# Routing of a mixture of experts from unscaled rows, first expert's rows selected on chip

### Which function is being tuned?

```python
def layer_norm(x, g, b):
    mu = jnp.mean(x, -1, keepdims=True); xc = x - mu
    return xc * lax.rsqrt(jnp.mean(xc * xc, -1, keepdims=True) + 1e-5) * g + b

# layer 1: token mixer = conv_module (ends in y = silu(c) @ w2 + b2)
x = layer_norm(alpha * x + conv_module(x, ...), ln_mix_g[1], ln_mix_b[1])
f = moe_swiglu(x, ...)
x = layer_norm(alpha * x + f, ln_ffn_g[1], ln_ffn_b[1])

def moe_swiglu(x, router, wg, wu, wd):          # D 1024, F 2816, 8 experts
    logits = x @ router                         # router (1024, 8)
    top_v, top_i = lax.top_k(logits, 2)
    probs = softmax(top_v)
    gate = sum(one_hot(top_i, 8) * probs[..., None], axis=1)
    for e in range(8):
        y += gate[:, e:e+1] * ((silu(x @ wg[e]) * (x @ wu[e])) @ wd[e])
    return y
```

### What does the change do?

The router's weights are multiplied by the norm's gain beforehand and the shift's part of the logits is computed once (`base`). The router then reads the centred, unscaled rows, in four groups of 32 columns of TensorE, and the inverse deviation is applied to each row's logits. The row-major copies are made from centred rows times gain, scaled by the row's inverse deviation on leaving PSUM; they lack the shift, which is added for the first expert with its bias, and for the rest by VectorE in the first expert's time, with a shift row loaded for it. The first expert's rows are selected from SBUF by f32 matmuls with a selection matrix and not fetched from DRAM; the prefetching indirect DMA ahead of it is gone. The storing of the rows and of the scaled residual sums comes later. Five expert tiles (before three) are split ahead of the gap. Filler matmuls are fewer, some of them 512 columns wide. Finding the other experts' rows, and counting, stand behind the first expert's first gate product.

```diff
+        sel_first = area("sel_first", [P, 3, P], F32, M0 + 18432)
         acc = area("acc", [P, 3, D], F32, M0 + 24576)
-        logits_t = area("logits_t", [E, NM], F32, M0 + 24576)
+        logits_t = area("logits_t", [P, NM], F32, M0 + 24576)
...
-        X_JOBS = [(i, half) for i in range(3) for half in range(2)]
+        X_JOBS = [(i, half) for half in range(2) for i in range(3)]
...
+        W2_SPLITS = ((T_W2 + 2,), (T_W2 + 3, T_MOE), (T_MOE + 1, T_MOE + 2), (T_MOE + 3, T_MOE + 4))
+        assert NW2 == len(W2_SPLITS)
+        ZG_ACT = 4
...
+                    sp.wait_ge(rows_added, i + 1)
+                    sp.dma_start(rows_dram[P * i:P * i + n, :], acc[0:n, i, :]).then_inc(rows_stored, 16)
...
+            def store_sums():
                 for i in range(3):
                     n = OUT_ROWS[i]
-                    sp.wait_ge(acc_ready, 2 * i + 2)
-                    sp.dma_start(sums_dram[P * i:P * i + n, :], acc[0:n, i, :]).then_inc(sums_stored, 16)
-                sp.dma_start(sums_dram[NM:NM + P, :], acc[:, 0, :]).then_inc(sums_stored, 16)
+                    sp.wait_ge(acc_ready, i + 1)
+                    sp.dma_start(sums_dram[P * i:P * i + n, :], xn[0:n, i, :]).then_inc(sums_stored, 16)
+                sp.dma_start(sums_dram[NM:NM + P, :], xn[:, 0, :]).then_inc(sums_stored, 16)
...
                         if j == RAW:
+                            sp.wait_ge(sel_ready, 2)
+                            sp.dma_start(shift_row[:], ln_mix_b[1, :].partition_broadcast(P)).then_inc(shift_landed, 16)
+                        elif j == 24:
                             store_rows()
+                        elif j == TE:
+                            store_sums()
...
             act.wait_ge(u_stored, 16 * (1 + ST_))
             split_x(2)
-            for i in range(NW2 + 1):
+            for i in range(NW2 + AHEAD - 2):
                 hi(T_W2 + 2 + i)
-            norm(3, ACT.Exp)
+            z, n, g, b = norms[3]
+            preload(ACT.Sqrt)
             for c in range(KC):
-                act.wait_ge(yg_done, KC * 3 + c + 1)
-                act.activation(norms[3][0](c), norms[3][0](c), ACT.Identity,
-                               bias=v(norms[3][3] + c)).then_inc(y_done, 1)
-
+                act.wait_ge(xc_done, KC * 3 + c + 1)
+                act.activation(sq[:, c, 0:n], z(c), ACT.Square).then_inc(sq_done, 1)
+            for c in range(ZG_ACT):
+                act.mul(cacc[:, c, :], z(c), v(g + c)).then_inc(zg_a, 1)
+            act.wait_ge(var_done, 4)
+            act.activation(rs[:, 0:n], ps[1][:, 0:n], ACT.Sqrt, bias=eps[:, 0:1]).then_inc(std_done, 1)
+            preload(ACT.Exp)
+
+            act.wait_ge(rs_ready, 2)
             for k, (i, half) in enumerate(X_JOBS):
                 n = OUT_ROWS[i]
                 act.wait_ge(turned, T_XJ + k + 1)
                 cols = slice(half * HALF, (half + 1) * HALF)
-                act.copy(xn[0:n, i, cols], ps[(3 + k) % 8][0:n, :]).then_inc(rows_copied, 1)
+                act.activation(xn[0:n, i, cols], ps[(3 + k) % 8][0:n, :], ACT.Copy,
+                               scale=rs_tok[0:n, i:i + 1]).then_inc(rows_copied, 1)
             act.wait_ge(gap_ready, 1)
             act.activation(prob[:, :, 1:2], prob[:, :, 0:1], ACT.Exp).then_inc(exp_done, 1)
+            act.wait_ge(rows_copied, len(X_JOBS))
             preload(ACT.Silu)
-            for k, (i, half) in enumerate(X_JOBS):
-                n = OUT_ROWS[i]
-                act.mul(acc[0:n, i, half * HALF:(half + 1) * HALF], ps[(3 + k) % 8][0:n, :],
-                        ALPHA).then_inc(acc_ready, 1)
...
+            def first_rows(half):
+
+                act.wait_ge(gathered, half + 1)
+                for c in range(4):
+                    f = 4 * half + c
+                    last = act.activation(xg_hi[:, f, :], ps[1 + half][:, c * P:(c + 1) * P], ACT.Identity,
+                                          bias=v(V_MB + KC + f))
+                last.then_inc(xg_hi_done, 1)
+
+            def residual_rows(i):
+
+                n = OUT_ROWS[i]
+                act.wait_ge(rows_added, i + 1)
+                act.mul(xn[0:n, i, :], acc[0:n, i, :], ALPHA).then_inc(acc_ready, 1)
...
+                if L == 3:
+                    fill(1, 512, 2)
...
-                keep_busy(KEEP_BUSY, 3 if L == 0 else 7)
+                if L == 3:
+                    pe.wait_ge(router_ready, 4)
+                    for c in range(KC):
+                        q = 32 * (c % 4)
+                        last = pe.matmul(ps[2][q:q + 32, 0:NM], router_wide[:, c, :], z(c),
+                                         start=(c < 4), stop=(c >= 4))
+                        if c >= 4:
+                            last.then_inc(routed, 1)
+                    return
+                if L == 1:
+                    pe.wait_ge(router_ready, 2)
+                    for c in range(KC):
+                        last = pe.matmul(ps[7][:, BASE:BASE + E], mean_mat[:], offset[:, c, :],
+                                         start=(c == 0), stop=(c == KC - 1))
+                    last.then_inc(base_done, 1)
+                keep_busy(KEEP_BUSY if L != 1 else 6, (3, 6, 7, 7)[L])
...
-            pe.wait_ge(router_landed, 16)
-            pe.wait_ge(z_done, Z_BEFORE[3] + KC)
-            for c in range(KC):
-                pe.wait_ge(y_done, KC + c + 1)
-                last = pe.matmul(ps[0][0:E, 0:NM], router[:, c, :], zT[:, c, META:NT],
-                                 start=(c == 0), stop=(c == KC - 1))
-            last.then_inc(routed, 1)
+            pe.wait_ge(std_done, 4)
+            for t in range(3):
+                m = OUT_ROWS[t]
+                last = pe.transpose(ps[1][0:m, t * P:(t + 1) * P], rs[:, P * t:P * t + m], ident[:])
+            last.then_inc(std_turned, 1)
             for k, (i, half) in enumerate(X_JOBS):
-                if k == 1:
-
+                if half == 0:
+                    pe.wait_ge(zg_a, min(4, ZG_ACT))
+                else:
+                    pe.wait_ge(zg_v, KC - ZG_ACT)
+                n = OUT_ROWS[i]
+                for c in range(4):
+                    last = pe.transpose(ps[(3 + k) % 8][0:n, c * P:(c + 1) * P],
+                                        cacc[:, 4 * half + c, P * i:P * i + n], ident[:])
+                last.then_inc(turned, 1)
+                if k == 0:
                     pe.wait_ge(logits_out, 1)
                     for t in range(3):
                         m = OUT_ROWS[t]
-                        last = pe.transpose(ps[2][0:m, t * E:(t + 1) * E], logits_t[:, P * t:P * t + m],
-                                            ident[0:E, 0:E])
+                        last = pe.matmul(ps[2][0:m, t * E:(t + 1) * E], logits_t[:, P * t:P * t + m], quad[:],
+                                         start=True, stop=True)
                     last.then_inc(logits_turned, 1)
-                n = OUT_ROWS[i]
-                for c in range(4):
-                    f = 4 * half + c
-                    last = pe.transpose(ps[(3 + k) % 8][0:n, c * P:(c + 1) * P],
-                                        zT[:, f, META + P * i:META + P * i + n], ident[:])
-                last.then_inc(turned, 1)
-
-            keep_busy(4, bank=1)
+
             pe.wait_ge(mask_ready, 1)
             for i in range(3):
                 for k in range(i + 1):
...
                     last = pe.matmul(ps[1][:, i * E:(i + 1) * E], (before if k == i else ones)[0:n, :], taken[0:n, k, :],
                               start=(k == 0), stop=(k == i))
             last.then_inc(placed, 1)
-            keep_busy(6, bank=2)
+            fill(1, 512, 2)
+            fill(1, 128, 2)
...
-                        pe.wait_ge(acc_ready, 6)
+                        pe.wait_ge(rows_copied, len(X_JOBS))
                     elif j == 1:
                         pe.wait_ge(found_moved, len(FINDS))
                     pe.wait_ge(silu_done, n * NB + (FC + max(0, j - 1)))
                     rows_block(ps[(j + 1) % 2], j, g)
+                    if j == 0 and isinstance(n, int) and n == 0:
+                        for k in range(3):
+                            m = OUT_ROWS[k]
+                            done = pe.matmul(ps[5][:, 256:256 + E], ones[0:m, :], taken[0:m, k, :],
+                                             start=(k == 0), stop=(k == 2))
+                        done.then_inc(counted, 1)
+                        find_rows(0, 0)
+                        find_rows(0, 1)
...
             pe.wait_ge(sel_ready, 1)
-            for i in range(3):
-                n = OUT_ROWS[i]
-                last = pe.matmul(ps[1][:, 0:3], sel[0:n, 0, i, :], row_cols[0:n, i, 0:3],
-                                 start=(i == 0), stop=(i == 2))
-            last.then_inc(first_found, 1)
-            keep_busy(11, bank=2)
-            for k in range(3):
-                n = OUT_ROWS[k]
```

(182 more changed lines are left out.)

15 lines of the change are left out of this document (1 added, 14 removed).

### What does the profiler show before the change?

How to read it: one execution, slowest core, us unless ns; L and a number is a source line. 1 busy time by engine, 2 the same in 40 slices (tenths; PEclk the granted TensorE clock), 3 DMA queues, 4 the chain that set the end, 5 groups by cost and what they waited for, 6 DMA issues and landing times.

```text
span 1228.7 us, 16171 instructions
## 1 busy us (share of the span) xinstructions
PE 1200.0 (98%) x6573; PEld 1039.0 (85%) x6573; DVE 966.3 (79%) x887; ACT 806.4 (66%) x867; POOL 38.8 (3%) x77
## 2 busy tenths in 40 slices
PE   9999999999998999999999999999999999999996
PEld 6999999989997877888888888888888888888885
DVE  5687434447898679888889889888888888888887
ACT  3746564335596477777777768768777777777772
POOL 3000000000000000010000000001001001001000
PEclk9999999999999999999999999999999999999999
DMA  9244544443193469999999999999999999999991
GB/s 246 91 155 155 165 144 152 157 137 104 46 316 106 144 212 364 369 354 372 386 361 368 388 367 353 387 373 371 382 369 357 392 365 346 393 376 344 395 360 51
DMA packets 171532, 346.26 MB, mean 282 GB/s; under 512 B 7058, under 2 KB 59634, under 8 KB 171418
## 3 DMA queue, kind: packets, MB, share of 16 engines
q1 hardware_dynamic: 168515, 335.34, 76.4%
q0 software_dynamic: 2736, 9.19, 3.0%
q10 hardware_dynamic: 199, 0.62, 0.2%
HBM read 336.87 MB, written 10.44 MB: 283 GB/s over the span
## 4 chain that ended last, share of the span: by engine, by line
PE 90%; DVE 7%; ACT 1%; DMA 1%; issue 1%; ACTq 0%; POOLq 0%; POOL 0%; DVEq 0%
PE bank L1358 39%; PE bank L1382 20%; PE bank L1193 19%; PE bank L1224 6%; DVE cacc L1647 3%; PE bank L1367 2%; PE bank L1178 1%; PE bank L1117 1%; DVE w_lo L1464 1%; DMA spool<-in_state_pool_dram 1%; PE bank L1155 1%; DVE sg L1544 1%; DVE cacc L1668 0%; DMA xg_rows<-rows_dram,row_in 0%; PE bank L1290 0%
## 5 line engine op out<-in xcount | busy, mean ns | idle before, releaser
L1464 DVE TENSOR_TENSOR w_lo<-raw,w_hi 128x2048 fp32r<-128x2048 f32 x309 | 704.3, 2290 | 164.1 <-ACT w_hi L777 162.9
L777 ACT CAST w_hi<-raw 128x2048 fp32r<-128x2048 f32 x309 | 588.9, 1915 | 248.1 <-PE bank L1358 80.7
L1358 PE MATMUL bank<-w_hi,xg_hi 128*128 128x512 f32 (+1 forms) x768 | 292.6, 381 | 0.1
L1358 PE MATMUL bank<-w_lo,xg_hi 128*128 128x512 f32 (+1 forms) x768 | 289.0, 376 | 0.0
L1358 PE MATMUL bank<-w_hi,xg_lo 128*128 128x512 f32 (+1 forms) x768 | 288.9, 376 | 0.0
L1193 PE MATMUL bank<-x_hi,w_hi 128*128 128x304 f32 (+1 forms) x544 | 166.8, 307 | 5.8 <-DVE x_lo L1551 3.7
L1358 PEld LDWEIGHTS bank<-w_hi,xg_lo 128*128 128x128 f32 x768 | 144.4, 188 | 29.1
L1358 PEld LDWEIGHTS bank<-w_hi,xg_hi 128*128 128x128 f32 x768 | 144.4, 188 | 28.0 <-issue 0.2
L1358 PEld LDWEIGHTS bank<-w_lo,xg_hi 128*128 128x128 f32 x768 | 144.5, 188 | 27.9
L1193 PE MATMUL bank<-x_lo,w_hi 128*128 128x304 f32 (+1 forms) x544 | 165.7, 305 | 0.0
L1193 PE MATMUL bank<-x_hi,w_lo 128*128 128x304 f32 (+1 forms) x544 | 165.1, 304 | 0.0
(11 more groups left out here) (247 smaller groups left out, 1079.3 us busy)
## 6 DMA issues: line engine op xcount, KB each, us to landing
raw<-in_moe_w_gate_dram SPq DMA_DIRECT2D x88, 1024.0 KB, 6.7
raw<-in_moe_w_up_dram SPq DMA_DIRECT2D x88, 1024.0 KB, 7.3
raw<-in_moe_w_down_dram SPq DMA_DIRECT2D x88, 1024.0 KB, 7.0
raw<-in_conv_w_dram SPq DMA_DIRECT2D x12, 1024.0 KB, 5.3
raw<-in_ffn_w_gate_dram SPq DMA_DIRECT2D x11, 1024.0 KB, 5.3
raw<-in_ffn_w_up_dram SPq DMA_DIRECT2D x11, 1024.0 KB, 5.3
raw<-in_ffn_w_down_dram SPq DMA_DIRECT2D x11, 1024.0 KB, 4.8
sums_dram<-acc SPq DMA_DIRECT2D x3, 512.0 KB, 3.7
```

The costliest lines, as they stand in the source:

```text
L777: act.copy(w_hi[t % HIGH][:], raw[raw_slot(t)][:]).then_inc(hi_ready, 1)
L1358: done = pe.matmul(bank[:, 0:w], x[:, f, :], m[:, c, :], start=(f == 0 and k == 0), stop=(f == KC - 1 and k == 2))
L1464: dve.tensor_tensor(w_lo[raw_slot(t)][:], raw[raw_slot(t)][:], w_hi[t % HIGH][:], ALU.subtract).then_inc(split_ready, 1)
```

### What were the times without the change?

| | |
|---|---|
| time, median of 3 (lowest to highest) | 1227.76 us (1227.38 to 1230.16) |
| profiled execution, its own time | 1230.47 us |
| its span | 1228.7 us |
| granted TensorE clock, mean | 0.995 |
| TensorE busy | 1200.0 us (98%) |
| VectorE busy | 966.3 us (79%) |
| ScalarE busy | 806.4 us (66%) |
| GpSimd busy | 38.8 us (3%) |
| chain that ended last | TensorE 90%, VectorE 7%, ScalarE 1%, DMA 1% |

### What was expected?

TensorE was taken to bound the experts, so the kernel loses what the gap loses. Removing 15.4 us and adding 5.7 and about 0.6 gave 9.1 us; less 2.4 given back, net 6.7: 1221 us, range 1217 to 1225.5.

### What happened to the run time?

Change in run time: +0.22%.

The changed kernel takes 1231.26 us (median, 1230.56 to 1232.97); the kernel before, timed beside it, 1228.46 us (1227.38 to 1230.72). The ratio is 1.0022, 95% interval 1.0013 to 1.0032: slower by 0.2%, where 1221 us was forecast.

A forecast was written before the change was run, and what follows sets the result against it.

The forecast's parts named there:

- the shift row and the row store: Beside the experts' weight loads: 1.7 MB more, absorbed by the ring because its loads wait for TensorE, so no cost.
- The rival named in advance: Around the gap: with fillers cut, granted clock halves, some 10 us of TensorE work lost, about 1231 us; slower given 0.06.
- a first expert matmul 9.1 us earlier: At the gap's end, 29.1 us before the change: first expert matmul near 440 us instead of 449.01.
- Scaling ahead of the router: Between the variance's end (427.06) and the router's start (430.84): scaling by the inverse deviation removed, 3.8 us saved.
- Router in four column groups: In the gap: most of the router's 4.04 us removed if the four column groups overlap, about 2.7 us saved.
- Fetch of the first expert's rows with its issue: In the chain ahead of the first expert: row fetch and its issue removed, 5.0 us saved.
- their transposes and rounding: Ahead of the first expert matmul: transposes, rounding and low part removed from the chain, 2.1 us saved.
- Selecting the first expert's rows: Added in the gap: 24 selecting f32 matmuls of 128 columns, 5.7 us by the fillers' 2.84 us for twelve.
- Two finds and a count: Inside the first expert's stream: two finds of 1.10 us each and the count, 2.4 us given back.
- The softmax steps: In the serial chain of the gap: softmax steps removed, about 1.0 us saved.
- finding the first expert's rows: In the serial chain of the gap: finding and copying the first expert's row numbers removed, 0.8 us saved.
- The two extra weight tiles split ahead of the gap: Ahead of the gap: the two extra splits fit in VectorE's waits while the last tiles run, no cost.

### Why was the prediction wrong?

1221 us was forecast, 1231.26 measured, 2.8 us above the kernel before instead of 6.7 below its 1227.8.

**The main cause: the load queue is held at its head, with more to move right after.** The prediction said that the shift row and the row store, 1.7 MB more beside the weights, would be absorbed by the ring of 11 slots, since its loads wait for TensorE, and so cost nothing. That is the step that failed. It counted bytes and not what the stores wait for, and it took the queue's wait for a free slot (338 us of the 600 from 600 to 1200 us) as room on the DMA engines. The row store stands in the same in-order queue as the weight loads, at a place where the last of its three parts still waits 9.9 us for an addition on VectorE, and from 479.6 to 490.8 us no weight tile was requested. The store of the residual sums, another 1.7 MB and placed 16 us later, kept the ring from refilling. At 528 us it was empty: TensorE stood still for 3.9 us, and the clock fell. With the row store alone four places further on the kernel took 1225.57 us instead of 1231.26; with the store of the sums alone moved behind the first expert, and the hold left, 1225.56; with the hold left and the row store's transfers moved behind it 1233.79. Neither the hold nor the bytes make the loss alone. Together they cost 5.7 us. The prediction had no term for the sums. The kernel before stores them too, but at 446.8 us, around the gap, where its DMA engines are busy for 0.35 of the time (425 to 450 us). In the experts they are busy throughout: 371 GB/s over 546 to 1150 us before, and 381 to 393 when the changed kernel is behind. That leaves some 20 GB/s at best to catch up with; as an estimate from these rates, 1.7 MB takes some 85 us to win back.

**The clock fell as a result, not as a cause.** The rival named in advance was a fall of the granted clock around the gap, with a time of about 1231 us. The time was right by accident: in the gap (417 to 440 us) the clock is at 1.00. (A fall just behind the gap did show in one other profile, that of the kernel with the row store moved on: 0.83 from 445 to 455 us, with TensorE busy all the time; why is not known.) It fell where the ring ran dry, to 0.62 and 0.70 in the two windows of 5 us from 530 to 540 us, and in them to 0.50, the lower of its two levels (1.2 and 2.4 GHz), from 532 to 538 us, after TensorE had stood still for some 4 us. 24 matmuls took 8.49 us there instead of 5.62, which is 2.9 us of the loss. In "TensorE: Matmul & The Clock Gate", section "What's actually happening", the Trainium skill says that the gate grants 1.2 GHz to an idle array and 2.4 GHz to a busy one. The trace agrees: the clock was at 1.00 up to the standstill, and low only from it on.

**A second cause was in no term: 64 bytes.** Three small new constants, less one that was dropped, moved the large tiles behind them by 64 bytes. The experts' blocks of 24 matmuls then take 5.62 us, not 5.60. The kernel before with nothing changed but this shift took 1231.06 us against 1228.82; the changed kernel with the row store moved on took 1225.57 with the shift and 1222.67 without it. That is 2.2 and 2.9 us, of which the six middle experts hold 1.8 and 2.0.

**The gap: direction right, size somewhat too large.** Forecast was a first expert matmul 9.1 us earlier; measured from the end of the convolution's matmuls the gap shrank by 7.2 us, from 29.1 to 21.9. Its terms, as forecast and as measured:
- Scaling ahead of the router, 3.8 us: gone. The router starts where the variance ends, at 424.26 us.
- Router in four column groups, 2.7 us: 2.9 measured, 4.04 to 1.11 us, a factor of 3.6. In "TensorE: Matmul & The Clock Gate", section "Measured speedup vs the span model", the Trainium skill gives 3.07 times for four row groups; the four column groups here overlap too, by more.
- Fetch of the first expert's rows with its issue, 5.0 us, and their transposes and rounding, 2.1 us: no longer ahead of its first matmul.
- Selecting the first expert's rows, taken at 5.7 us for 24 f32 matmuls by the fillers' pace: 8.31 us. This is the mis-sized term, 346 ns each and not 237. The fillers (the matmuls that only fill TensorE's waits) were no good measure for it. Why is open: the selecting matmuls load new rows each time, but the fillers have a weight load as long before each of their two passes (192 ns, against 190 for the 128-row ones).
- Two finds and a count, moved into the first expert, 2.4 us given back: 2.09 and 0.15, 2.2 us.
- The softmax steps, 1.0 us, and finding the first expert's rows, 0.8 us, both off the chain, and turning the deviations, 0.6 us added: not measured one by one.
- The two extra weight tiles split ahead of the gap, nothing: right, TensorE did not wait for them.

The sum from the measured terms closes: 7.2 us won in the gap, against 2.2 given back, 5.7 lost by the starved ring and 2.2 by the 64 bytes, is 2.9 us slower, and 2.8 was measured. Without the two causes the forecast nearly comes out: with the row store four places on and the tiles in their old places the kernel took 1222.67 us, 6.15 us below the 1228.82 of the kernel before beside it (ratio 0.9955, interval 0.9942 to 0.9969), where 6.7 was forecast.

### What carries over to other kernels?

The queue that fed the ring here issued in order: a store put into such a queue is priced by what it waits for at that place, and not only by its bytes. A queue that waits for free slots is no sign of room on the DMA engines: read their busy share. Ask of each such wait when it is met by the timeline, and what else must be moved before the ring is full again, because slack that covers one disturbance doesn't cover two. When a new constant is added to a kernel bound by TensorE, keep the addresses of the old tiles, or time the kernel before with the same shift.

### What did the runs show of the hardware?

The place of a tile in SBUF changes the pace of matmuls that are otherwise the same: 64 bytes more, and the 577.1 us of six experts became 578.9 in the kernel before, and 577.0 became 579.0 in the changed one (535.6 to 1114.6 us). It goes the other way for the convolution's last block of 48 matmuls, which takes 6.43 us in the old places and 6.38 in the new ones. Of the operands of the experts' matmuls the stationary ones were moved; the moving ones, the weight tiles, stayed where they were. Which of the moved tiles does it, and why, was not tried.

A starved ring shows late. The queue was held at 479.6 us, and TensorE stood still only at 528, with the queue long released and DMA at 393 GB/s; the chain there leads back to a weight tile, and the wait that caused it lay 37 to 48 us back, in the queue itself.
